# Per-head k/q norm scalars computed in the gate setup, and the masked blocks of the triangular inverse computed ahead of their loop

**Profile.** One profiled execution on the slowest core, in us unless ns is written; L12 is line 12 of the kernel. 1 busy time (PEld: TensorE's weight loads), 2 busy tenths in 40 slices (PEclk: granted clock), 3 DMA queues, 4 the chain that ended last, 5 costly groups with the idle time before them and its releaser, 6 DMA issues.

```text
span 10709.9 us, 134816 instructions; the slowest of 8 cores (10644.9 to 10709.9 us)
## 1 busy us (share of the span) xinstructions
PE 5319.5 (50%) x36346; PEld 3140.6 (29%) x36346; DVE 4032.6 (38%) x8197; ACT 4359.6 (41%) x12213; POOL 735.2 (7%) x1192
## 2 busy tenths in 40 slices
PE   4344444444444444444444444434343588887777
PEld 1232333333323333333333332323231122222344
DVE  1444444444444444444444444444442100001222
ACT  0233333333333434334343433333334588884111
POOL 0010111101010000010100010000000000000000
PEclk7555555555555555555555565565566799998676
DMA  4000000000000000000000000000005100001222
GB/s 162 29 17 11 18 13 17 15 14 17 15 12 14 19 11 14 21 9 21 13 19 11 14 19 16 14 21 14 19 15 151 58 2 2 2 2 54 93 103 91
DMA packets 102508, 316.29 MB, mean 30 GB/s; under 512 B 36800, under 2 KB 49408, under 8 KB 87568
## 3 DMA queue, kind: packets, MB, share of 16 engines
q1 hardware_dynamic: 94256, 261.52, 7.5%
q0 software_dynamic: 7520, 46.14, 1.3%
HBM read 273.90 MB, written 33.72 MB: 29 GB/s over the span
## 4 chain that ended last, share of the span: by engine, by line
PE 36%; DVE 27%; ACT 15%; issue 14%; DMA 5%; POOL 1%; DVEq 1%; ACTq 1%; SPq 0%; POOLq 0%
PE psb L144 32%; DVE s_sgt L447 7%; PE psb L148 4%; DVE s_t L172 2%; ACT s_PT L158 2%; DVE s_hb L162 2%; ACT s_junk L158 2%; DVE s_c0Xb L162 1%; DMA s_wst<-w 1%; DMA s_xt<-xs 1%; DVE s_SstC L172 1%; DVE s_rc L959 1%; ACT s_sgt L158 1%; DVE s_sgt L166 1%; DVE s_cv L162 1%
## 5 line engine op out<-in xcount | busy, mean ns | idle before, releaser
L158 ACT ACTIVATE s_PT<-psb,s_negC 128x512 bf16<-128x512 f32 x2112 | 1234.1, 737 | 402.2 <-PE psb L144 339.6
L148 PE MATMUL psb<-s_identb,s_hb 128*128 128x128 bf16 (+1 forms) x1600 | 135.9, 234 | 1651.9 <-DVE s_hb L162 1077.2
L144 PE MATMUL psb<-s_PT,s_Vs 128*65 128x512 bf16 x2112 | 838.4, 402 | 147.2 <-ACT s_PT L158 25.6
L447 DVE RECIPROCAL s_sgt<-s_sgt 128x512 f32<-128x512 f32 x232 | 777.9, 3353 | 25.0 <-DVE s_sgt L166 1.4
L144 PE MATMUL psb<-s_hT,s_wb 128*128 128x132 bf16 x7968 | 686.8, 264 | 25.0 <-ACT s_hT L177 25.0
L144 PEld LDWEIGHTS psb<-s_hT,s_wb 128*128 128x128 bf16 x7968 | 666.8, 122 | 43.0 <-issue 39.7
L148 PEld LDWEIGHTS psb<-s_identb,s_hb 128*128 128x128 bf16 (+1 forms) x1600 | 106.6, 119 | 1698.5 <-issue 1698.5
L959 DVE RECIPROCAL s_rc<-s_osb 1x512 f32<-1x512 f32 x32 | 107.0, 3344 | 1181.4 <-ACT s_osb L177 1180.8
L144 PE MATMUL psb<-s_g,s_tri 128*128 128x4 f32 x200 | 55.9, 350 | 881.4 <-DVE s_g L166 881.4
L158 ACT ACTIVATE s_sgt<-psb 128x512 f32<-128x512 f32 x232 | 138.8, 598 | 788.3 <-DVE s_cv L162 495.6
L144 PE MATMUL psb<-s_QTs,s_KTd 64*128 64x512 bf16 x2112 | 427.1, 404 | 57.0 <-DMA s_QTs<-qT_s 57.0
(11 more groups left out here) (300 smaller groups left out, 11894.1 us busy)
## 6 DMA issues: line engine op xcount, KB each, us to landing
s_w2s<-w2b_s SPq DMA_DIRECT2D x64, 1024.0 KB, 5.0
s_xt<-xs SPq DMA_DIRECT2D x100, 512.0 KB, 4.4
s_rp<-rope SPq DMA_DIRECT2D x66, 640.0 KB, 4.4
s_wst<-w POOLq DMA_DIRECT2D x32, 1024.0 KB, 6.3
s_wmst<-wmod SPq DMA_DIRECT2D x6, 4096.0 KB, 16.5
s_wst<-win SPq DMA_DIRECT2D x4, 2832.0 KB, 10.0
w2b_s<-s_w2c POOLq DMA_DIRECT2D x16, 512.0 KB, 3.0
s_xo<-xown SPq DMA_DIRECT2D x16, 512.0 KB, 3.7
```

The source lines that it names most:

```text
L144: return self.op("pe", lambda g: g.matmul(out_ap, lhsT_ap, rhs_ap, start=start, stop=stop), reads=[lhsT_b, rhs_b], writes=[out_b])
L148: return self.op("pe", lambda g: g.transpose(out_ap, in_ap, id_ap), reads=[in_b, id_b], writes=[out_b])
L158: return self.op("act", lambda g: g.activation(out_ap, in_ap, func, **kw), reads=[in_b] + list(extra_reads), writes=[out_b] + list(extra_w ...
L447: kb.op("dve", lambda g: g.reciprocal(sgt[:, :], sgt[:, :]), reads=[sgt], writes=[sgt])
```

**Old kernel.**

- median of 2 runs: 10715.65 us (10680.3 to 10750.99)
- profiled execution, its own time: 10710.93 us
- span of the slowest core (core 3): 10709.9 us; cores 10644.9 to 10709.9 us
- busy over the span: PE 50%, ACT 41%, DVE 38%, PEld 29%, POOL 7%
- stretch 5000 to 6000 us (DeltaNet): PE 437.14, ACT 396.51, DVE 448.42, POOL 89.50 us busy; granted TensorE clock 0.59
- stretch 8500 to 9500 us (attention): PE 808.44, ACT 854.19, DVE 88.53 us busy; granted clock 0.91
- chain that ended last: PE 36%, DVE 27%, ACT 15%, issue 14%, DMA 5%, POOL 1%

**Computes.**

```python
def _l2n(x):
    return x * lax.rsqrt(jnp.sum(x * x, axis=-1, keepdims=True) + NORM_EPS)
...
    gc = jnp.cumsum(chunks(g), axis=-1)
    decay = jnp.exp(jnp.where(incl, gc[..., :, None] - gc[..., None, :], -jnp.inf))
    kb = kc * bc[..., None]
    lower = jnp.where(strict, jnp.einsum('nbhid,nbhjd->nbhij', kb, kc) * decay, 0.0)
    t_inv = lax.linalg.triangular_solve(eye + lower, ..., lower=True, unit_diagonal=True)
    u = t_inv @ (vc * bc[..., None])
    w = t_inv @ (kb * jnp.exp(gc)[..., None])
    g_last = gc[..., -1]
    k_dec = kc * jnp.exp(g_last[..., None] - gc)[..., None]
    qs = chunks(q) * (dk ** -0.5)        # qs * exp(gc) and (qs kc^T) * decay follow
...
    # per chunk: v_new = u - w s;  s = s * exp(g_last) + k_dec^T v_new
    #            o = (qs exp(gc)) s + intra v_new
```

**Patch.** Squares, sums and inverse roots of k (and of q, for own tiles) leave the two chains and go to the end of `gdn_gates`, for four heads at a time, into buffers of the set `F`. The chain loses two yields (three in own tiles). The products of `Zb` with the masks 1 to 3 leave the loop over `mi` and are made together, ahead of the first `Xb`, into three buffers (`Eb`, and `Cb` and `U2b`, which were allocated and unused).

```diff
--- before.py
+++ after.py
@@ -388,6 +388,8 @@
                               ("e_", 4), ("egl", 4), ("dgl", 4), ("el", 4), ("ngc", 4), ("negbeta", 4)):
                     setattr(self, nm, kb.sb([128, w], F32, f"{nm}{i}"))
                 self.zs = kb.sb([128, 512], F32, f"zs{i}")
+                for nm in ("ssk", "rk", "c1", "c2", "ssq_", "rq", "cq", "cqe"):
+                    setattr(self, nm, kb.sb([128, 4], F32, f"{nm}F{i}"))
 
         fsets = [FS(0), FS(1)]
 
@@ -492,6 +494,7 @@
                     setattr(self, nm, kb.sb([128, HW], F32, n + nm))
 
         chains = [CH(0), CH(1)]
+        junkF = kb.sb([128, 128], BF16, "junkF")
         SstC = [[kb.sb([128, HW], F32, f"SstC{d_}{hp}") for hp in range(2)] for d_ in range(2)]
         SbfC = [[kb.sb([128, HW], BF16, f"SbfC{d_}{hp}") for hp in range(2)] for d_ in range(2)]
         for d_ in range(2):
@@ -547,6 +550,18 @@
             kb.act(F.el, F.el[:, :], F.dgl, F.dgl[:, :], AF.Exp)
             if own:
                 kb.ts("dve", F.ngc, F.ngc[:, :], F.gcs, F.gcs[:, 0:4], -1.0, None, ALU.mult)
+            for hh in range(4):
+                kb.act(junkF, junkF[:, :], F.cv, F.cv[:, H(hh)], AF.Square, accum=F.ssk[:, hh:hh + 1], extra_writes=[F.ssk])
+            rsq(F.rk, F.ssk, EPS)
+            kb.tt("dve", F.c1, F.c1[:, :], F.rk, F.rk[:, :], F.beta, F.beta[:, :], ALU.mult)
+            kb.tt("dve", F.c1, F.c1[:, :], F.c1, F.c1[:, :], F.e_, F.e_[:, :], ALU.mult)
+            kb.tt("dve", F.c2, F.c2[:, :], F.rk, F.rk[:, :], F.el, F.el[:, :], ALU.mult)
+            if own:
+                for hh in range(4):
+                    kb.act(junkF, junkF[:, :], F.cv, F.cv[:, H(8 + hh)], AF.Square, accum=F.ssq_[:, hh:hh + 1], extra_writes=[F.ssq_])
+                rsq(F.rq, F.ssq_, EPS)
+                kb.ts("dve", F.cq, F.cq[:, :], F.rq, F.rq[:, :], float(DK) ** -0.5, None, ALU.mult)
+                kb.tt("dve", F.cqe, F.cqe[:, :], F.cq, F.cq[:, :], F.e_, F.e_[:, :], ALU.mult)
 
         def gdn_chain(ds, vis, own, C, res, F):
             hp = C.hp
@@ -563,35 +578,21 @@
                         kb.mm(pb_, pb_[:, H(lh)], identb, identb[:, :], acc_b, acc_b[:, H(lh)], start=False, stop=True)
                 return pb_
 
-            for lh, hh in enumerate(hs):
-                kb.act(C.junk2, C.junk2[:, :], F.cv, F.cv[:, H(hh)], AF.Square, accum=C.ssk[:, lh:lh + 1], extra_writes=[C.ssk])
-            rsq(C.rk, C.ssk, EPS)
-            yield
-            kb.tt("dve", C.c1, C.c1[:, :], C.rk, C.rk[:, :], F.beta, F.beta[:, g2], ALU.mult)
-            kb.tt("dve", C.c1, C.c1[:, :], C.c1, C.c1[:, :], F.e_, F.e_[:, g2], ALU.mult)
-            kb.tt("dve", C.c2, C.c2[:, :], C.rk, C.rk[:, :], F.el, F.el[:, g2], ALU.mult)
-            yield
             def scl(dst, dcol, src_col, sc_b, sc_ap):
                 kb.act(dst, dst[:, H(dcol)], F.cv, F.cv[:, H(src_col)], AF.Identity, scale=sc_ap, extra_reads=[sc_b])
 
             for lh, hh in enumerate(hs):
-                scl(C.kn, lh, hh, C.rk, C.rk[:, lh:lh + 1])
+                scl(C.kn, lh, hh, F.rk, F.rk[:, hh:hh + 1])
                 scl(C.vb, lh, 4 + hh, F.beta, F.beta[:, hh:hh + 1])
-                scl(C.kbg, lh, hh, C.c1, C.c1[:, lh:lh + 1])
-                scl(C.kd, lh, hh, C.c2, C.c2[:, lh:lh + 1])
+                scl(C.kbg, lh, hh, F.c1, F.c1[:, hh:hh + 1])
+                scl(C.kd, lh, hh, F.c2, F.c2[:, hh:hh + 1])
                 yield
             tr2(C.knT, C.kn)
             yield
             if own:
                 for lh, hh in enumerate(hs):
-                    kb.act(C.junk2, C.junk2[:, :], F.cv, F.cv[:, H(8 + hh)], AF.Square, accum=C.ssq_[:, lh:lh + 1], extra_writes=[C.ssq_])
-                rsq(C.rq, C.ssq_, EPS)
-                kb.ts("dve", C.cq, C.cq[:, :], C.rq, C.rq[:, :], float(DK) ** -0.5, None, ALU.mult)
-                kb.tt("dve", C.cqe, C.cqe[:, :], C.cq, C.cq[:, :], F.e_, F.e_[:, g2], ALU.mult)
-                yield
-                for lh, hh in enumerate(hs):
-                    scl(C.qs, lh, 8 + hh, C.cq, C.cq[:, lh:lh + 1])
-                    scl(C.qd, lh, 8 + hh, C.cqe, C.cqe[:, lh:lh + 1])
+                    scl(C.qs, lh, 8 + hh, F.cq, F.cq[:, hh:hh + 1])
+                    scl(C.qd, lh, 8 + hh, F.cqe, F.cqe[:, hh:hh + 1])
                 yield
                 tr2(C.qsT, C.qs)
                 yield
@@ -616,6 +617,10 @@
             kb.tt("pool", C.Nk, C.Nk[:, :], C.Nb, C.Nb[:, :], imk, imk[:, 0, mk], ALU.mult)
             kb.tt("pool", C.Zk, C.Zk[:, :], C.Zb, C.Zb[:, :], imk, imk[:, 0, mk], ALU.mult)
             yield
+            Es = (C.Eb, C.Cb, C.U2b)
+            for mi in (1, 2, 3):
+                kb.tt("pool", Es[mi - 1], Es[mi - 1][:, :], C.Zb, C.Zb[:, :], imk, imk[:, mi, mk], ALU.mult)
+            yield
             kb.tt("dve", C.Xb, C.Xb[:, :], C.Nk, C.Nk[:, :], identrep, identrep[:, mk], ALU.add)
             yield
             for lvl in range(1, 4):
@@ -634,9 +639,7 @@
                 kb.tt("dve", C.Xb, C.Xb[:, :], C.Xb, C.Xb[:, :], pX, pX[:, 0:HW], ALU.add)
                 yield
             for mi in (1, 2, 3):
-                kb.tt("pool", C.Eb, C.Eb[:, :], C.Zb, C.Zb[:, :], imk, imk[:, mi, mk], ALU.mult)
-                yield
-                pU1 = mm2(C.Eb, C.Xb)
+                pU1 = mm2(Es[mi - 1], C.Xb)
                 tr2(C.Yb, C.Xb, e="dve")
                 yield
                 kb.cp("act", C.U1b, C.U1b[:, :], pU1, pU1[:, 0:HW])
```

**Effect.** The kernel now needs 1.2% more time.

The changed kernel takes 10824.55 us (median of 11 runs, 10817.96 to 10899.77) against 10714.69 us before (median of 10): a ratio of 1.0116, with a 95% interval from 1.0092 to 1.0140. It is slower by 1.2% by the ratio of the fast runs; the two medians alone differ by 1.0%.

What follows compares the result with a forecast made beforehand. No engine is full in the DeltaNet stretch; interleaved generators and in-order engines bound it, so latencies add. Norms (0.5 to 1 us a tile, q again) and order (0.5 to 2) make about 1.3 us over 100 tiles: 10590 us, range 10400 to 10730.

Steps and rivals of the forecast that it cites:

- the price of the work behind the gates: End of the front's gates: squares and halved roots for four heads return some 2.2 to 2.6 us, in front of waiting chain work.
- strongest way to the other side: Squares ending the gates hold ACT 2.6 us (5.2 before own tiles), exposed; scalings delay the front; plus 1 us a tile, 10815 us.
- for q in own tiles the same again: Norms of q in own tiles: moving them saves another 0.5 to 1 us a tile, as for k.
- the forecast's trade: Norms moved from tile start to gates: 2.8 us freed, 2.2 to 2.6 us returned; sum put at minus 0.5 to 1 us.
- 0.5 to 2 us a tile from the order: Chain one to three rounds further when the front ends; Ds and Nb, 0.8 us each, partly move under the front's reciprocals.
- saving at the start: Tile start on ACT: two chains' squares and roots, 2.8 us, leave; eight scalings, 2.3 us, replace them and leave a full later stretch.
- the masked blocks bring next to nothing: Masked products on GpSimd, 0.69 us each: they wait for a matmul while the chain is busy elsewhere; only GpSimd's idle time moves.

**Why the prediction was wrong.**

The prediction gave 10590 us, in a range of 10400 to 10730, as a sum of small savings in each of the 100 tiles; the kernel took 10824.55 us against 10714.69, a ratio of 1.0116. In what follows the front is the preparation of the next tile, which ends with its gates; the chains work on the tile before it; an own tile is one that also needs q; the stage is the DeltaNet stage, read from one execution of each kernel.

**The main cause.** The change moves the norms of the next tile to the end of the front's gates, where the two chains have long been waiting for the gates to end. Every square and root there delays the chains one for one: they hold ScalarE for 324 us in all. With the same squares and roots issued where ScalarE waits for VectorE, the kernel took 10565.25 us, and its DeltaNet stage 308 us less than the changed one; with no squares and roots at all, 333 us less. So the norms cost about 333 us at their new place. With the norms alone moved, the stage rose by 56 us, from 7672.9 to 7729.4 us; by subtraction the old place must have cost some 250 to 275 us (an estimate: the kernel without squares and roots has a stage 211 us shorter than the kernel before, though it has the masked blocks moved too, at 37 to 65 us). The change swapped one exposed place for a slightly worse one, and the better one was a few lines further up. The second cost is the masked blocks: by themselves they made the stage 37 us longer, and beside the moved norms 65 us. 56 and 65 are the 122 us, to rounding.

**Right: the price of the work behind the gates.** 2.2 to 2.6 us a tile, and 5.2 us ahead of own tiles, was the forecast. In the changed kernel ScalarE works from 4135.65 to 4138.15 on the norms of k, 2.5 us, and where q comes too the way from the copy of the gate sums to the chain's first addition grew from 0.42 to 5.94 us. The forecast's strongest way to the other side had this work exposed, the scalings at the start delaying the front and nothing hidden, at plus 1 us a tile and 10815 us. Its mechanism was there: the work was exposed, and where a scan-1 tile is in the front and a scan-2 tile in the chains the gates ended 2.4 us later. That its number was met to 10 us is in part luck, since it had no term for the masked blocks: the norms alone took 10772.64 us. What the forecast did not weigh is that the old place was exposed almost as much. Its own figures do not give its saving either: 2.8 us freed less 2.2 to 2.6 us returned is 0.2 to 0.6 us a tile, not 0.5 to 1.

**Wrong: "for q in own tiles the same again", a saving of 0.5 to 1 us.** The norms of q left the chains in one interval and went into the gates of another. In the sixteen intervals in which the front prepares an own tile of scan 1 while the chains work on a tile of scan 2 without q, the chains have no squares of q to lose, and the gates gain four. They went from 70.62 to 76.79 us, 99 us in all; with the norms alone moved they still took 76.40 us. Half of this is not the squares: with the two or three yields that the change took from the chains put back empty, and so the eight scalings no longer ahead of the next tile's square, they took 73.67 us. In the sixteen that follow, own tile in the chains and an ordinary one in the front, where the squares of q were taken out, the net gain was 1.34 us each, 21 us in all. In the fourteen intervals with q on both sides, where the forecast's trade holds, the time stayed: 108.30 us before, 108.22 after. Work hoisted from a consumer into a producer changes its neighbours, and the sum has to be made for each pair of neighbours.

**Wrong: 0.5 to 2 us a tile from the order.** The prediction read from one tile that the decays and the matrix made of them (`Ds` and `Nb`) stand behind the gates, and counted on them moving under the front's reciprocals, as the chains have two or three yields less. That tile was of the one kind where this is so, 16 of the 98 intervals. There it was worth something: with the yields put back these intervals took 82.75 us for 80.53. In the intervals with a scan-1 tile in the chains and a scan-2 tile in the front, the chain before the change had its first masks at 33.69 us and then waited until 48.22 us for VectorE to reach its first `Xb`, which stands behind the gates. After the change it had them at 27.19 us, and the copy of `u_` near its end still came at 65.59 us for 63.71. Six and a half microseconds of head start went into a wait that was there already. With the yields put back, and so the head start taken away, the stage was 25 us shorter. The head start also brought GpSimd's masked products beside two short `tensor_scalar` of the front's convolution input, which took 28 us more in all with the norms alone moved than their usual 0.24 us each, against 2 us before; no run shows how much of the 56 us that is.

**Too small a saving at the start.** Eight scalings took the place of the squares there, 2.3 us for 2.8 us, as forecast. That is all the start gives: in the intervals with a scan-1 tile in the chains and a scan-2 tile in the front the time from the chain's copy of `u_` to the next tile's square fell from 7.09 to 6.63 us. The scalings that left the later stretch freed little: the gates' end (`s_el`) came only 0.72 us earlier in those intervals, and with an ordinary or an own tile of scan 1 in the front it came 2.4 and 1.1 us later.

**Wrong: the masked blocks bring next to nothing.** The chain did not wait for GpSimd's products, and that was right: nothing was to be gained. But three products for each chain in one burst meet other work than three spread over the loop. The burst fell beside the convolution and the gates of the front, whose `tensor_scalar` instructions went, where they met it, from 0.17 to 0.52 us (four columns) and from 0.43 to 0.58 or 0.85 us (512 columns). With the blocks alone the kernel took 10773.33 us, a ratio of 1.0054; with the same burst made to wait until the gates were over it took 10721.63 us, a ratio of 0.9986, and `s_negbeta` kept its 0.17 us.

**Left open.** Whether and why the burst costs the stage 65 us beside the moved norms and 37 us without them: the longer `tensor_scalar` instructions of the gates and the convolution account for 28 us of the one and 31 us of the other, and by whole-kernel ratios the halves simply add up, 1.0054 and 1.0066 against 1.0116.

**What to carry to other kernels.**

When generators are interleaved on in-order engines, work that is moved is worth what its new place is worth: look for the engine's own waits on another engine (here a median of 3.4 us on ScalarE ahead of an Exp of the convolution in the kernel before, while VectorE forms a reciprocal) and put it there, and ask at the end of a producer who is already waiting for it. Read the wait of each kind of tile, not that of one tile, before a head start is counted as a gain. Moving work of an idle engine forward is not free either, if it then runs beside instructions of another engine that it slows, as GpSimd's burst did with VectorE's `tensor_scalar` here.

**What the runs showed of the hardware.**

A VectorE `tensor_scalar` from SBUF to SBUF (float32, four columns, 0.17 us) took 0.52 us in 29 of 100 tiles beside a burst of GpSimd `tensor_tensor` of 0.67 us each, and one of 512 columns 0.58 or 0.85 us for 0.43 us, while additions with an operand in PSUM kept their 0.42 us beside the same burst. An addition of 256 columns with both operands in SBUF, 0.42 us, took 0.80 us in 35 of 100 tiles beside GpSimd's first masked products, in the kernel before already. A square with its sum over 128 columns holds ScalarE about 0.49 us, 0.31 and 0.19 us for its two instructions, so four of them and a root cost as much as nine of the scalings at their spacing of 0.29 us.
